# The half-swap of the rotary embedding: a constant matmul on TensorE, or four DMAs inside SBUF

**Trace summary.** The page is one execution under the profiler, slowest core; times in us unless marked ns, Lnnn a source line. Parts: engine busy times, 40 slices in busy tenths (PEclk is TensorE's granted clock), DMA queues, the critical chain, the costliest instruction groups (busy, mean ns, idle before and its releaser), DMA issues.

```text
span 1354.2 us, 24654 instructions
## 1 busy us (share of the span) xinstructions
PE 1326.3 (98%) x9565; PEld 1300.4 (96%) x9565; DVE 817.6 (60%) x1248; ACT 636.0 (47%) x1007; POOL 137.5 (10%) x155
## 2 busy tenths in 40 slices
PE   6999999999999999999999999999999999999998
PEld 6999999998999999999999999999899899999998
DVE  5755544687776865554386556447876677555532
ACT  4544334654356644434364444336434675444333
POOL 2000000461000300000030000005600020000000
PEclk9999999999999999999999999999999999999999
DMA  7555555453344455455545554555433345454552
GB/s 179 171 173 162 164 163 154 140 144 86 94 122 122 115 147 155 144 143 151 151 125 150 145 155 136 153 151 156 108 86 93 102 124 169 143 154 144 147 147 67
DMA packets 352010, 187.43 MB, mean 138 GB/s; under 512 B 6448, under 2 KB 348876, under 8 KB 351944
## 3 DMA queue, kind: packets, MB, share of 16 engines
q1 hardware_dynamic: 348368, 177.49, 46.4%
q0 software_dynamic: 2736, 8.03, 1.8%
q10 hardware_dynamic: 840, 0.99, 0.3%
HBM read 182.17 MB, written 4.33 MB: 138 GB/s over the span
## 4 chain that ended last, share of the span: by engine, by line
PE 90%; DVE 5%; DVEq 1%; DMA 1%; issue 1%; ACT 1%; ACTq 0%; POOL 0%; SPq 0%; POOLq 0%
PE ps L653 28%; PE ps L655 27%; PE ps L654 27%; DVE w_l L519 1%; PE ps L919 1%; PE ps L847 1%; PE ps L822 1%; PE ps L944 1%; PE ps L957 1%; DMA par_in<-in_ret_norm_dram 0%; DMA raw<-in_w_out_dram 0%; DVE z L1562 0%; DVE y L1340 0%; PE ps L933 0%; PE ps L706 0%
## 5 line engine op out<-in xcount | busy, mean ns | idle before, releaser
L653 PE MATMUL ps<-xn_l,w_h 128*128 128x320 f32 x1840 | 581.0, 316 | 2.5 <-DVE xn_l L1329 2.5
L654 PE MATMUL ps<-xn_h,w_l 128*128 128x320 f32 x1840 | 569.7, 310 | 0.0
L655 PE MATMUL ps<-xn_h,w_h 128*128 128x320 f32 x1840 | 569.6, 310 | 0.0
L519 DVE TENSOR_TENSOR w_l<-raw,w_h 128x1024 fp32r<-128x1024 f32 (+1 forms) x340 | 408.3, 1205 | 169.4 <-ACT w_h L510 169.1
L510 ACT ACTIVATE w_h<-raw 128x1024 fp32r<-128x1024 f32 (+1 forms) x342 | 352.8, 1035 | 229.3 <-DMA raw<-in_ffn_w_down_dram 126.7
L653 PEld LDWEIGHTS ps<-xn_l,w_h 128*128 128x128 f32 x1840 | 346.5, 188 | 8.2 <-DVE xn_l L1329 4.5
L654 PEld LDWEIGHTS ps<-xn_h,w_l 128*128 128x128 f32 x1840 | 346.6, 188 | 1.7
L655 PEld LDWEIGHTS ps<-xn_h,w_h 128*128 128x128 f32 x1840 | 346.3, 188 | 0.0
L653 PE MATMUL ps<-hid_l,w_h 128*128 128x320 f32 x704 | 217.8, 309 | 0.0
L655 PE MATMUL ps<-hid_h,w_h 128*128 128x320 f32 x704 | 217.7, 309 | 0.0
L654 PE MATMUL ps<-hid_h,w_l 128*128 128x320 f32 x704 | 217.7, 309 | 0.0
(11 more groups left out here) (256 smaller groups left out, 1160.0 us busy)
## 6 DMA issues: line engine op xcount, KB each, us to landing
raw<-in_ffn_w_up_dram SPq DMA_DIRECT2D x176, 512.0 KB, 3.9
raw<-in_ffn_w_down_dram SPq DMA_DIRECT2D x64, 448.0 KB, 3.7
raw<-in_w_in_dram SPq DMA_DIRECT2D x54, 512.0 KB, 3.8
raw<-in_ffn_w_down_dram SPq DMA_DIRECT2D x32, 512.0 KB, 3.9
raw<-in_w_out_dram SPq DMA_DIRECT2D x16, 512.0 KB, 4.0
const<-in_tables_dram POOLq DMA_DIRECT2D x8, 298.0 KB, 4.5
x_in<-in_x_prompt_dram SPq DMA_DIRECT2D x1, 1024.0 KB, 6.6
scores<-in_cache_diff_k_dram POOLq DMA_DIRECT2D x2, 512.0 KB, 5.4
```

The lines of the kernel that those rows point to most:

```text
L519: dve.tensor_tensor(w_l[s][:, 0:cols], raw[s][:, 0:cols], w_h[s][:, 0:cols], ALU.subtract).then_inc(w_lo, 1)
L653: pe.matmul(out, w_h[s][:, w], xl, start=first, stop=False)
L654: pe.matmul(out, w_l[s][:, w], xh, start=False, stop=False)
L655: return pe.matmul(out, w_h[s][:, w], xh, start=False, stop=last)
```

**Old kernel.**

| | before |
|---|---|
| median of 3 runs | 1356.25 us (1355.6 to 1357.31) |
| the profiled execution | 1355.96 us, span 1354.2 us |
| granted TensorE clock, mean | 0.998 |
| PE busy | 1326.3 us (98%) |
| DVE busy | 817.6 us (60%) |
| ACT busy | 636.0 us (47%) |
| queue of the weight loads, share of the 16 DMA engines' span | 46.4% |
| weight loads of `w_in` on SyncE's queue | 54 of 512.0 KB, median 3.8 us from issue to landing |
| PE busy from 290 to 300 us, from 300 to 310 us | 9.69 of 10, 9.46 of 10 |
| DVE busy from 290 to 300 us, from 300 to 310 us | 7.08 of 10, 9.25 of 10 |

**Reference program.**

```python
def _rotary(x, pos):
    half = x.shape[-1] // 2                      # 32
    inv = ROPE_BASE ** (-jnp.arange(half, dtype=jnp.float32) / half)
    ang = pos.astype(jnp.float32)[:, None] * inv[None, :]
    cos = jnp.cos(ang)[None, :, None, :]
    sin = jnp.sin(ang)[None, :, None, :]
    xf = x.astype(jnp.float32)
    x1, x2 = xf[..., :half], xf[..., half:]
    return jnp.concatenate([x1 * cos - x2 * sin, x1 * sin + x2 * cos], axis=-1).astype(x.dtype)
...
    q_r = _rotary(rq.reshape(b, t, H_R, DK_R), pos)
    k_r = _rotary(rk.reshape(b, t, H_R, DK_R), pos) * DK_R ** -0.5
```

**Patch.** The constant matrix, its matmul and its PSUM banks go. As soon as VectorE has written tile n of `z`, SyncE issues four DMAs, each of 32 partitions by 320 elements, that copy it with exchanged halves into `y`; they stand in SyncE's stream behind the load of weight tile 11 + n. The sign moves into the table of sines. VectorE waits for the four DMAs instead of for the matmul, and its product with the sines is taken from `y` in SBUF instead of from PSUM. TensorE's first `level` no longer waits for `rot` 1.

```diff
-        elif kind in ("gla_o", "rot", "ret_s", "ret_o"):
+        elif kind == "rot":
+            dve.append(f"rot{n}")
+        elif kind in ("gla_o", "ret_s", "ret_o"):
             pe.append(f"{kind}{n}")
             dve.append(f"{kind}{n}")
...
-    rot = np.zeros((P, P))
-    for g in (0, 64):
-        for i in range(32):
-            rot[g + 32 + i, g + i] = -1.0
-            rot[g + i, g + 32 + i] = 1.0
-    add("rot", rot)
...
-    add("sin", np.sin(ang.astype(np.float32)))
+    add("sin", np.sin(ang.astype(np.float32)) * np.where(r % 64 < 32, -1.0, 1.0)[:, None])
...
                 for v in range(N_MIX):
                     c = 0 if v == 0 else RANK + W_IN_TILE[v - 1] * P
                     load(l, U_MIX + v, slot(l, U_MIX + v), columns(ins["w_in"], l, slice(c, c + P)), KD)
+                    n = v - RQ - 7
+                    if 0 <= n < 4:
+                        sp.wait_ge(evac, l * GROUPS + G_MIX + RQ + n + 2)
+                        for g in range(0, P, 32):
+                            sp.dma_start(y[g:g + 32, n, :], z[g ^ 32:(g ^ 32) + 32, RQ + n, :]).then_inc(turned_halves[n], 16)
...
                         after(pe, l, "act", "kct1")
-                        after(pe, l, "dve", "rot1")
...
-                elif kind == "rot":
-                    pe.wait_ge(evac, l * GROUPS + G_MIX + RQ + n + 2)
-                    if n >= 2:
-                        shared_free(l, kind, n)
-                    else:
-                        after(pe, l, "act", "abs")
-                        after(pe, l, "dve", "minus")
-                    mark("pe", pe.matmul(ps[:, ROT_BANK[n], 0:T], C("rot"), z[:, RQ + n, :], start=True, stop=True), f"rot{n}")
...
                 elif kind == "rot":
-                    zt, t = z[:, RQ + n, :], y[:, 7, :]
-                    after(dve, l, "pe", f"rot{n}")
-                    dve.drain()
-                    dve.tensor_tensor(t, ps[:, ROT_BANK[n], 0:T], C("sin"), ALU.mult)
+                    zt, t = z[:, RQ + n, :], y[:, n, :]
+                    dve.wait_ge(turned_halves[n], (l + 1) * 64)
+                    dve.tensor_tensor(t, t, C("sin"), ALU.mult)
                     dve.tensor_tensor(zt, zt, C("cos"), ALU.mult)
                     dve.drain()
                     mark("dve", dve.tensor_tensor(zt, zt, t, ALU.add), f"rot{n}")
```

More of the change, by code:

```diff
@@ L179 @@
 MILESTONES = milestones()
-READER = {"tok": ("act", "tok"), "rot": ("dve", "rot"), "ret_kt": ("act", "ret_kt"), "ketok": ("act", "ketok"), "ret_s": ("dve", "ret_s"),
+READER = {"tok": ("act", "tok"), "ret_kt": ("act", "ret_kt"), "ketok": ("act", "ketok"), "ret_s": ("dve", "ret_s"),
           "ret_state": ("dve", "ret_state"), "ret_o": ("dve", "ret_o"), "ret_mu": ("dve", "ret_xc"), "stat": ("act", "sqrt_")}
 SHARED = [(kind, "" if not arg else arg[0]) for kind, *arg in SCHEDULE
-          if kind in READER and (kind, *arg) not in (("rot", 0), ("rot", 1), ("stat", "b"), ("stat", "c"))]
-ROT_BANK = (6, 7, 3, 3)
+          if kind in READER and (kind, *arg) not in (("stat", "b"), ("stat", "c"))]
 def constants():
@@ L273, in build @@
         NCONST = sum(n for _, n in table_at.values())
-        FIRST = table_at["rot"][0]
+        FIRST = table_at["cos"][0]
         N_PAR = 16 * 10
@@ L389, in build @@
         masks_loaded = sem("masks_loaded")
+        turned_halves = [sem(f"rotary_halves_exchanged{n}") for n in range(4)]
         par_mm = sem("par_mm")
```

**Estimate beforehand.** It took TensorE's stream plus short waits for VectorE as the bound in the first third of each layer's mixer: 1356.25 - 2.4 (4.2 - 2.1 + 0.3) + 0.8 for DMA stalls, about 1354.6 us, range 1351.8 to 1357.3.

**Effect.** Slower: a run takes 0.63% more time than it did.

The change makes the kernel slower: 1364.78 us (1363.15 to 1365.32) against 1355.92 us (now the median of four runs), 1.0063 times the time before (95% interval 1.0051 to 1.0075), that is 8.9 us by the medians. The profiled execution took 1365.32 us, span 1363.5 us, mean granted clock 0.991 where it was 0.998.

What follows compares the result with a forecast made beforehand.

Steps and rivals of the forecast that it cites:

- The matmuls are worth 0.53 us each, 4.2 us, of which 2.1 us reach the end: First third of each layer's mixer: eight constant matmuls leave TensorE's stream, 0.53 us each, 4.2 us, 2.1 us coming back.
- half of it reaches the end: Third and fourth exchange, before TensorE's 1.0 us masked-copy wait: that wait lengthens, about 1.1 us a layer, 2.1 in all.
- The dropped wait of level 0 gives 0.3 us: First layer, first level of scores: TensorE no longer waits for the second rotated tile, saving 0.3 us.
- The first group of rows has time: First group of small DMAs in each layer: its exchanged rows come in time, so no stall was priced.
- the second costs 0 to 0.7 us a layer, 0.8 us in all: Second group of small DMAs, queued behind a weight load: VectorE stalls 0 to 0.7 us a layer, about 0.8 in all.
- The product from SBUF has no term in the sum: VectorE's multiplication by sines, now from SBUF: slowed beside GpSimd only in the rival, with no separate size.
- The rival: Second group 2 us late, sine product slowed, VectorE some 2.5 us later a layer: near 1359.5 us; slower by over 0.2%: 0.11.

**Why the prediction was wrong.**

It forecast 1354.6 us, a little less than before, with 11 chances in 100 of a kernel slower by over 0.2%; the kernel took 1364.8 us, 8.9 us more than before.

The main cause: in this stretch VectorE sets the pace, TensorE has slack, and the change took work from TensorE and made VectorE's longer and later. Four kernels show it in steps. With the product of tile and sines read from SBUF instead of PSUM, and nothing else changed, the kernel took 1359.5 us, 4.1 us more than before: the product's records rose from 0.49 to as much as 1.41 us beside GpSimd, and TensorE's waits for VectorE grew by 3.9 us. With the matmuls taken away as well it took 1360.6 us, no gain. With the exchanging DMAs and VectorE's wait for them added it took 1364.4 us, 3 to 4 us more: the late rows. The changed kernel also drops the wait of TensorE's first level for the second rotation, and took 1364.8 us, no difference. So the operand and the late rows are two parts of about the same size, and the matmuls paid for neither.

- **The matmuls are worth 0.53 us each, 4.2 us, of which 2.1 us reach the end.** That half of it reaches the end was the step that failed for the gain. Leaving the matmuls out of the kernel with the SBUF operand gave 1360.6 against 1359.5 us, with 4.1 us more waiting on TensorE; this agrees with the price of 4.2 us on TensorE, and nothing of it reached the end. The prediction took only the third and fourth rotation for paced by VectorE; but the evacuation of tile 7 and the copy of level 0 stand behind the first two in VectorE's list just as well. The row that spoke of it was there: TensorE stood 0.3 us for rotation 1 at level 0.
- **The dropped wait of level 0 gives 0.3 us.** It gave nothing. With the DMAs in place it made no difference (1364.8 without the wait, 1364.4 us with it). Without DMAs the kernel was 2.1 us slower by the medians for having dropped it (1362.7 against 1360.6 us), but the intervals overlap. What is shown is the mechanism: level 0 comes early and releases GpSimd's next product at 291.2 us in place of 293.0, and this works beside rotation 1, whose last step took 1.71 us in place of 0.49.
- **The first group of rows has time, the second costs 0 to 0.7 us a layer, 0.8 us in all.** This step failed for the cost. VectorE stood 1.97 us for the first group and 0.77 us for the second in the first layer and 0.81 us for the first group in the second layer, 3.6 us in all. Missing was the price of the issue: 0.59 us of SyncE for each DMA, 2.4 to 3.5 us for four, which also pushed the next load of weights from 284.7 to 287.9 us and the second group behind it. That these loads came later cost nothing: the same 32 DMAs in the kernel before, unread, left it at 1354.9 us.
- **The product from SBUF has no term in the sum.** It stood only in the rival, and by itself it cost 4.1 us.
- **The rival: rows 2 us late and the product slowed beside GpSimd, near 1359.5 us.** Both of its mechanisms were real, with the first group of rows the later one in place of the second. It was given too little chance, and its price was 5.3 us short: 1359.5 us is what the operand alone costs, and it lacked the clock.
- **No term for the clock.** A wait of 3.9 us was followed by stretches at the level of 1.2 GHz, in which a step of TensorE's stream took 0.26 us in place of 0.15. With most of the waits filled by unread matmuls, and VectorE as late as ever, the kernel took 1360.9 us: 3.9 us were the clock. It is no part of what the operand costs: with the operand alone the granted clock was 0.998 over all executions, with the matmuls gone as well 0.995, in the changed kernel 0.993. So the eight matmuls, whose removal gave no time, had also kept the clock up. As a rough balance, 7.8 us more waiting, less 4.2 us of matmuls, plus 3.9 us of clock are 7.5 of the 8.9 us; the waits are of one execution each, and the rest is not placed.

What GpSimd does to VectorE is described in the Trainium skill, "SBUF — State Buffer", "Who interferes with whom": a VectorE instruction with two inputs in SBUF contends with a GpSimd instruction that reads SBUF; one with at most one such input, outside the modes that use two ports, does not. The traces agree: the same product was 0.49 us in all eight records with PSUM as one input and 0.49 to 1.41 us with both in SBUF.

With the four rotary steps moved behind levels 1 to 4, where their rows had long landed, the changed kernel took 1358.1 us. It is still 1.0015 times the kernel before (1.0006 to 1.0025): this one other order did not make the exchange by DMAs pay, and no further one was tried.

**What to carry to other kernels.**

Before pricing what a change takes off the busiest engine, ask whose list the next common wait hangs on: a busy share of 98% hid that TensorE had slack at the levels, and 4.2 us taken from it came back as 4.1 us of waiting and a lower clock (0.995 for 0.998). A matmul whose result VectorE reads from PSUM also keeps that read out of GpSimd's way; moving the operand to SBUF has a price of its own, to be looked up in GpSimd's timeline; here it was 4.1 us for eight products. Small DMAs inside SBUF are priced by the issue, count times 0.6 us on one engine, plus the landing, and whoever waits for them should come that much later in its list; and new waits on TensorE are to be priced with the slower clock behind them, here 3.9 us for 7.8 us of waiting.

**What the runs showed of the hardware.**

- A DMA of 32 rows of 1280 bytes inside SBUF held SyncE for 0.59 us by the median (0.51 to 1.64), much as a 512 KB load did (0.38 and 0.58 us in that stretch), and landed 1.8 to 3.6 us after its issue.
- Thirty-two such DMAs, unread, beside the stream of weights (46.4% of the DMA engines' time) changed nothing that can be measured (1354.9 us, ratio 0.9996).
- TensorE's stream of weight products took 0.26 us a step at the granted 1.2 GHz and 0.15 us at 2.4 GHz: less than twice.
- The granted clock fell behind short waits too: with no wait for VectorE at the levels above 1.8 us it was 0.69 from 308 to 312 us in the kernel with the rotary steps moved.
- Freeing a dependence can put two engines in each other's way: level 0 early set a GpSimd product beside VectorE's rotation, whose last step took 1.71 us in place of 0.49. The time was 1362.7 against 1360.6 us, with overlapping intervals.
